# Decoder trunk on eight cores: a new table that places the pieces of five engine programs

### Which function is being tuned?

```python
def trunk_layer(x, pe, ...):
    h = rmsnorm(x, g_pre_mix)
    proj = h @ w_in                                  # q | k | v | u, 1024 -> 1280
    q, k = rope(q, pos), rope(k, pos)
    attn = sink_attention(q, k_all, v_all, ...)      # window 128, 8 query heads, 2 kv heads
    pooled = pool_mix(u_ext, pos, pool_w, pool_scale)
    mix = concatenate([rmsnorm(attn, g_attn), rmsnorm(pooled, g_pool)]) @ w_out
    x = x + rmsnorm(mix, g_post_mix)
    ff = square(relu(rmsnorm(x, g_pre_mlp) @ w_up)) @ w_down       # 1024 -> 4096 -> 1024
    x = x + rmsnorm(ff, g_post_mlp)
    return x + sigmoid(x @ w_ple_gate + b_ple_gate) * (pe @ w_ple), ...
```

### Which lines change?

Every entry of `PLAN` gets new numbers (they are also listed in another order, which has no effect by itself). The sorted list is another one, so each of the five engine programs holds the same instructions, with the same buffers and waits, in another order, and the blocks of the ring are fetched in the order that follows from it.

In group 0, `v` moves on TensorE from ahead of the eight `qk` pieces to behind the third, `pmm` moves in among the last `qk` and `cmP` from ahead of the three `pv` to behind them. On ScalarE `esk` (the exponential of the sinks, 128x4) moves from behind `cpr` to ahead of the second `pe`, and `cpr` from there to behind the second `ps`. On GpSimd the five `cm` casts are issued ahead of the `oe` sums, no longer behind them. On TensorE `dm` of group 4 moves from between the two halves of `up` of group 5 into its `down`.

```diff
 
 PLAN = {
-    ("tab", 0, 0): (141.37, 0.0), ("xm", 0, 0): (281.28, 0.0), ("xr", 0, 0): (-85.34, 0.0), ("v", 0, 0): (727.16, 0.0),
-    ("ve", 0, 0): (146.96, 0.0), ("k", 0, 0): (648.77, 0.0), ("kr", 0, 0): (207.77, 0.0), ("cmP", 0, 0): (841.07, 0.0),
-    ("cpr", 0, 0): (179.36, 0.0), ("cmA", 0, 0): (1368.84, 0.0), ("car", 0, 0): (1690.92, 0.0),
...
-    ("ct", 0, 0): (270.48, 1.21), ("ct", 0, 1): (251.72, 0.27), ("out", 0, 0): (1460.16, 0.95),
-    ("oe", 0, 0): (1710.47, 0.35), ("m3", 0, 0): (1744.1, 2.3), ("m4", 0, 0): (1764.37, 0.12),
...
-    ("tn", 0, 0): (3734.07, 0.41), ("tn", 0, 1): (3762.62, 1.77), ("qk", 0, 0): (751.07, 2.13),
-    ("ex", 0, 0): (127.75, 3.35), ("mk", 0, 0): (157.27, 0.02), ("pv", 0, 0): (958.54, 0.38),
...
-    ("esk", 0, 0): (616.18, 0.0), ("pwp", 0, 0): (234.97, 0.0), ("wpl", 0, 0): (2171.69, 0.0),
...
-    ("tbs", 0, 0): (91.84, 0.0), ("tbc", 0, 0): (94.77, 0.0), ("cm", 0, 0): (1727.95, 0.65),
-    ("tab", 1, 0): (1669.86, 0.0), ("xm", 1, 0): (964.45, 0.0), ("xr", 1, 0): (1425.83, 0.0),
...
-    ("m5", 4, 0): (6077.62, 0.0), ("hr", 4, 0): (6073.47, 0.0), ("dm", 4, 0): (8086.72, 0.0),
...
-    ("down", 5, 2): (8234.12, 0.4), ("down", 5, 3): (8313.04, 1.08),
...
+    ("cm", 0, 0): (1053.7753, 44.4036), ("cmA", 0, 0): (1242.4424, 0.0), ("cmA", 1, 0): (2251.4508, 0.0),
...
+    ("cmA", 5, 0): (6830.2573, 0.0), ("cmP", 0, 0): (1164.9013, 0.0), ("cmP", 1, 0): (2228.4685, 0.0),
...
+    ("cmP", 5, 0): (6569.0407, 0.0), ("cpr", 0, 0): (976.035, 0.0), ("cpr", 1, 0): (2092.6963, 0.0),
...
+    ("dm", 2, 0): (5505.4061, 0.0), ("dm", 3, 0): (7082.2978, 0.0), ("dm", 4, 0): (8454.9293, 0.0),
...
+    ("down", 5, 0): (8299.2728, 9.4842), ("down", 5, 1): (8452.8223, 1.6728), ("down", 5, 2): (8467.0703, 2.5261),
+    ("down", 5, 3): (8640.1197, 11.2034), ("esk", 0, 0): (93.9239, 0.0), ("ex", 0, 0): (80.7562, 0.3951),
...
+    ("m2", 5, 0): (7598.0881, 0.0), ("m3", 0, 0): (1717.889, 5.5499), ("m3", 1, 0): (2740.4287, 6.7044),
...
+    ("oe", 5, 0): (6851.222, 1.9388), ("old", 0, 0): (7226.601, 0.0), ("out", 0, 0): (1536.9939, 16.7995),
...
+    ("ps", 4, 0): (5378.4832, 34.2858), ("ps", 5, 0): (6681.4237, 19.8921), ("pv", 0, 0): (1034.9631, 3.757),
...
+    ("qk", 0, 0): (943.7074, 4.5276), ("qk", 1, 0): (2181.3269, 8.88), ("qk", 2, 0): (3196.7136, 13.3776),
...
+    ("v", 0, 0): (952.9664, 0.0), ("v", 1, 0): (2082.1408, 0.0), ("v", 2, 0): (2749.7614, 0.0),
...
+    ("xm", 1, 0): (1217.5029, 0.0), ("xm", 2, 0): (2303.9606, 0.0), ("xm", 3, 0): (3938.9575, 0.0),
...
 }
```

More of the change, by code:

```diff
@@ L73 @@
 PLAN = {
-    ("tab", 0, 0): (141.37, 0.0), ("xm", 0, 0): (281.28, 0.0), ("xr", 0, 0): (-85.34, 0.0), ("v", 0, 0): (727.16, 0.0),
-    ("ve", 0, 0): (146.96, 0.0), ("k", 0, 0): (648.77, 0.0), ("kr", 0, 0): (207.77, 0.0), ("cmP", 0, 0): (841.07, 0.0),
-    ("cpr", 0, 0): (179.36, 0.0), ("cmA", 0, 0): (1368.84, 0.0), ("car", 0, 0): (1690.92, 0.0),
[3 rows of a table removed]
-    ("ue", 0, 0): (101.83, 2.51), ("pool", 0, 0): (211.29, 1.01), ("pmm", 0, 0): (766.93, 0.11),
[4 rows of a table removed]
-    ("xb", 0, 0): (3665.6, 5.38), ("gate", 0, 0): (3683.19, 0.23), ("gate", 0, 1): (3691.29, 0.04),
[5 rows of a table removed]
@@ L91 @@
-    ("down", 0, 0): (3212.16, 15.63), ("down", 0, 1): (3446.22, 4.67), ("down", 0, 2): (3496.6, 0.02),
-    ("down", 0, 3): (3497.47, 0.05), ("hs", 0, 0): (-168.53, 0.0), ("hm", 0, 0): (477.38, 0.0),
-    ("hx", 0, 0): (-52.83, 0.0), ("hh", 0, 0): (92.89, 0.0), ("hkr", 0, 0): (186.95, 0.0),
-    ("esk", 0, 0): (616.18, 0.0), ("pwp", 0, 0): (234.97, 0.0), ("wpl", 0, 0): (2171.69, 0.0),
-    ("wpp", 0, 0): (3691.85, 0.0), ("so", 0, 0): (2130.84, 0.0), ("old", 0, 0): (8348.9, 0.0),
-    ("tbs", 0, 0): (91.84, 0.0), ("tbc", 0, 0): (94.77, 0.0), ("cm", 0, 0): (1727.95, 0.65),
@@ L97 @@
-    ("tab", 1, 0): (1669.86, 0.0), ("xm", 1, 0): (964.45, 0.0), ("xr", 1, 0): (1425.83, 0.0),
-    ("v", 1, 0): (2039.18, 0.0), ("ve", 1, 0): (1942.47, 0.0), ("k", 1, 0): (1875.84, 0.0),
-    ("kr", 1, 0): (1784.23, 0.0), ("cmP", 1, 0): (2223.92, 0.0), ("cpr", 1, 0): (2067.09, 0.0),
-    ("cmA", 1, 0): (2245.2, 0.0), ("car", 1, 0): (2133.86, 0.0), ("m2", 1, 0): (2703.36, 0.0),
[3 rows of a table removed]
-    ("pool", 1, 0): (1854.75, 0.03), ("pmm", 1, 0): (2201.04, 0.97), ("pe", 1, 0): (2014.64, 1.51),
[4 rows of a table removed]
-    ("gate", 1, 0): (4961.85, 0.38), ("gate", 1, 1): (4969.39, 3.38), ("tn", 1, 0): (4671.38, 0.62),
[5 rows of a table removed]
@@ L115 @@
[L115 to L118, removed]
[14 rows of a table removed]
-    ("re", 2, 1): (4864.2, 2.58), ("down", 2, 0): (5110.54, 0.14), ("down", 2, 1): (5258.42, 2.75),
@@ L134 @@
[L134 to L137, removed]
[14 rows of a table removed]
-    ("re", 3, 1): (5992.05, 1.92), ("down", 3, 0): (5981.03, 7.8), ("down", 3, 1): (6405.83, 7.24),
-    ("down", 3, 2): (6489.71, 5.89), ("down", 3, 3): (6697.46, 0.82), ("tab", 4, 0): (4937.62, 0.0),
@@ L154 @@
-    ("xm", 4, 0): (5089.63, 0.0), ("xr", 4, 0): (5085.42, 0.0), ("v", 4, 0): (5189.07, 0.0),
-    ("ve", 4, 0): (5213.03, 0.0), ("k", 4, 0): (5159.9, 0.0), ("kr", 4, 0): (5194.76, 0.0),
-    ("cmP", 4, 0): (5287.22, 0.0), ("cpr", 4, 0): (5259.44, 0.0), ("cmA", 4, 0): (5345.76, 0.0),
[14 rows of a table removed]
-    ("re", 4, 1): (7402.46, 0.09), ("down", 4, 0): (7735.73, 0.0), ("down", 4, 1): (7894.82, 1.41),
-    ("down", 4, 2): (7911.96, 0.15), ("down", 4, 3): (7934.67, 0.56), ("tab", 5, 0): (6117.2, 0.0),
-    ("xm", 5, 0): (5931.66, 0.0), ("xr", 5, 0): (6047.93, 0.0), ("v", 5, 0): (6373.09, 0.0),
@@ L174 @@
-    ("ve", 5, 0): (6440.9, 0.0), ("k", 5, 0): (6037.78, 0.0), ("kr", 5, 0): (6197.31, 0.0),
-    ("cmP", 5, 0): (6582.49, 0.0), ("cpr", 5, 0): (6539.32, 0.0), ("cmA", 5, 0): (6763.78, 0.0),
[14 rows of a table removed]
-    ("re", 5, 1): (7909.83, 0.38), ("down", 5, 0): (8138.22, 1.27), ("down", 5, 1): (8205.2, 0.02),
-    ("down", 5, 2): (8234.12, 0.4), ("down", 5, 3): (8313.04, 1.08),
+    ("car", 0, 0): (1286.5058, 0.0), ("car", 1, 0): (2254.5007, 0.0), ("car", 2, 0): (3468.1367, 0.0),
+    ("car", 3, 0): (4487.6359, 0.0), ("car", 4, 0): (5551.0299, 0.0), ("car", 5, 0): (6734.786, 0.0),
@@ new lines @@
+    ("cm", 0, 0): (1053.7753, 44.4036), ("cmA", 0, 0): (1242.4424, 0.0), ("cmA", 1, 0): (2251.4508, 0.0),
+    ("cmA", 2, 0): (3455.9789, 0.0), ("cmA", 3, 0): (4389.4401, 0.0), ("cmA", 4, 0): (5478.6385, 0.0),
+    ("cmA", 5, 0): (6830.2573, 0.0), ("cmP", 0, 0): (1164.9013, 0.0), ("cmP", 1, 0): (2228.4685, 0.0),
+    ("cmP", 2, 0): (3281.2058, 0.0), ("cmP", 3, 0): (4371.6598, 0.0), ("cmP", 4, 0): (5353.7462, 0.0),
+    ("cmP", 5, 0): (6569.0407, 0.0), ("cpr", 0, 0): (976.035, 0.0), ("cpr", 1, 0): (2092.6963, 0.0),
@@ new lines @@
+    ("cpr", 2, 0): (3453.0476, 0.0), ("cpr", 3, 0): (4354.6481, 0.0), ("cpr", 4, 0): (5500.258, 0.0),
[6 rows of a table added]
+    ("dm", 5, 0): (8742.5557, 0.0), ("down", 0, 0): (3202.5961, 14.6602), ("down", 0, 1): (3442.7346, 2.4594),
+    ("down", 0, 2): (3473.0933, 1.4804), ("down", 0, 3): (3496.9863, 0.0292), ("down", 1, 0): (4011.5228, 37.426),
+    ("down", 1, 1): (4283.3297, 7.3736), ("down", 1, 2): (4334.6103, 5.9122), ("down", 1, 3): (4375.0208, 1.309),
+    ("down", 2, 0): (5075.2339, 0.3746), ("down", 2, 1): (5264.8184, 2.7588), ("down", 2, 2): (5284.6019, 3.6458),
@@ new lines @@
+    ("down", 2, 3): (5385.552, 0.5643), ("down", 3, 0): (6287.9737, 0.5144), ("down", 3, 1): (6383.4357, 13.3682),
+    ("down", 3, 2): (6485.2247, 14.5401), ("down", 3, 3): (6715.5399, 14.9691), ("down", 4, 0): (7975.4708, 1.1576),
+    ("down", 4, 1): (8049.6568, 4.083), ("down", 4, 2): (8067.3507, 4.0689), ("down", 4, 3): (8122.9353, 5.2872),
+    ("down", 5, 0): (8299.2728, 9.4842), ("down", 5, 1): (8452.8223, 1.6728), ("down", 5, 2): (8467.0703, 2.5261),
+    ("down", 5, 3): (8640.1197, 11.2034), ("esk", 0, 0): (93.9239, 0.0), ("ex", 0, 0): (80.7562, 0.3951),
[6 rows of a table added]
@@ new lines @@
+    ("gate", 0, 1): (3669.1384, 9.114), ("gate", 1, 0): (4828.7247, 12.6422), ("gate", 1, 1): (4939.2253, 28.9258),
+    ("gate", 2, 0): (5539.5291, 15.7327), ("gate", 2, 1): (5627.3684, 3.4202), ("gate", 3, 0): (7458.9598, 0.1077),
+    ("gate", 3, 1): (7569.5508, 11.8127), ("gate", 4, 0): (8751.4707, 4.0936), ("gate", 4, 1): (8932.3727, 27.3065),
+    ("gate", 5, 0): (9015.3837, 585.9711), ("gate", 5, 1): (10941.59, 11819.258), ("h", 0, 0): (-934.582, 10.4504),
[25 rows of a table added]
+    ("oe", 5, 0): (6851.222, 1.9388), ("old", 0, 0): (7226.601, 0.0), ("out", 0, 0): (1536.9939, 16.7995),
@@ new lines @@
+    ("out", 1, 0): (2344.1693, 5.2662), ("out", 2, 0): (3465.6579, 0.0211), ("out", 3, 0): (4430.0071, 28.2559),
+    ("out", 4, 0): (5532.2817, 0.9328), ("out", 5, 0): (7148.5368, 28.1369), ("pa", 0, 0): (206.9995, 8.5136),
[8 rows of a table added]
+    ("pmm", 1, 0): (2184.9377, 11.5609), ("pmm", 2, 0): (2907.1056, 100.4024), ("pmm", 3, 0): (4312.8148, 4.1343),
+    ("pmm", 4, 0): (5269.4954, 4.5886), ("pmm", 5, 0): (6497.4776, 14.0746), ("pn", 0, 0): (206.673, 0.1672),
```

(8 more changed lines are left out.)

### What does the profiler show before the change?

How to read it: one execution, slowest core, us unless ns; L and a number is a source line. 1 busy time by engine, 2 the same in 40 slices (tenths; PEclk the granted TensorE clock), 3 DMA queues, 4 the chain that set the end, 5 groups by cost and what they waited for, 6 DMA issues and landing times.

```text
span 905.5 us, 17317 instructions; the slowest of 8 cores (902.3 to 905.5 us)
## 1 busy us (share of the span) xinstructions
PE 801.9 (89%) x5136; PEld 470.5 (52%) x5136; DVE 441.9 (49%) x908; ACT 407.8 (45%) x851; POOL 388.6 (43%) x452
## 2 busy tenths in 40 slices
PE   2655957799788999999899999899999899999987
PEld 0232522455345555655456555556665556668854
DVE  4773885589442053763454594335673324203214
ACT  3145344554544455245545245654444634324423
POOL 4044466246516656024685124654423732310434
PEclk9865976999989999999999999999999999999999
DMA  8999799899968678514586513486435575558983
GB/s 163 192 209 242 181 108 113 233 185 212 214 210 213 203 250 254 189 47 146 198 269 219 201 48 140 160 274 212 178 102 186 163 249 205 208 189 286 304 245 118
DMA packets 28201, 174.69 MB, mean 193 GB/s; under 512 B 4496, under 2 KB 5776, under 8 KB 10128
## 3 DMA queue, kind: packets, MB, share of 16 engines
q1 hardware_dynamic: 20944, 138.58, 45.4%
q0 software_dynamic: 6880, 34.93, 23.5%
q10 hardware_dynamic: 288, 0.08, 0.1%
HBM read 174.95 MB, written 32.90 MB: 230 GB/s over the span
## 4 chain that ended last, share of the span: by engine, by line
PE 75%; DVE 8%; issue 5%; ACT 5%; POOL 4%; DMA 2%; DVEq 0%; ACTq 0%; SPq 0%; POOLq 0%
PE ps L856 26%; PE ps L841 24%; PE ps L821 6%; PE ps L867 5%; PE ps L663 3%; PE ps L632 3%; PE ps L733 2%; PE ps L677 2%; POOL accP L622 2%; DMA xH<-xin 2%; DVE rt L1240 1%; PE ps L877 1%; DMA ring<-scr_dn 1%; PE ps L760 1%; DVE mixb L1328 1%
## 5 line engine op out<-in xcount | busy, mean ns | idle before, releaser
L856 PE MATMUL ps<-h1T,ring 128*128 128x384 bf16 (+1 forms) x1536 | 247.1, 319 | 1.7 <-DMA ring<-scr_dn 1.7
L841 PE MATMUL ps<-rot,ring 128*128 128x384 bf16 (+1 forms) x1440 | 223.0, 316 | 0.8 <-ACT hr L1042 0.7
L856 PEld LDWEIGHTS ps<-h1T,ring 128*128 128x128 bf16 x1536 | 148.5, 98 | 96.9 <-issue 16.2
L841 PEld LDWEIGHTS ps<-rot,ring 128*128 128x128 bf16 x1440 | 140.6, 98 | 81.8 <-issue 2.6
L1348 DVE TENSOR_TENSOR h1T<-hr 128x384 bf16<-128x384 bf16 (+1 forms) x192 | 84.3, 451 | 161.8 <-ACT hr L1042 161.3
L1042 ACT ACTIVATE hr<-ps 128x384 bf16<-128x384 f32 (+1 forms) x192 | 89.9, 473 | 110.3 <-PE ps L841 80.5
L622 POOL TENSOR_TENSOR accP<-accP,sq 128x384 f32<-128x384 f32 (+1 forms) x102 | 100.1, 981 | 65.7 <-ACT sq L895 53.5
L622 POOL TENSOR_TENSOR accB<-accB,sq 128x384 f32<-128x384 f32 (+1 forms) x42 | 41.1, 980 | 189.0 <-ACT sq L895 187.9
L867 PE MATMUL ps<-rot,ring 128*128 128x384 bf16 (+1 forms) x384 | 69.0, 321 | 4.2 <-DVE th L1359 1.9
L1441 POOL TENSOR_TENSOR xbuf<-xbuf,mixb 128x384 f32<-128x384 f32 (+1 forms) x48 | 46.7, 1004 | 50.4 <-DVE mixb L1328 50.4
L1359 DVE SCALAR_TENSOR_TENSOR th<-th,ps 128x384 f32<-128x384 f32 (+1 forms) x48 | 25.5, 532 | 73.3 <-ACT th L1072 73.2
(11 more groups left out here) (183 smaller groups left out, 982.6 us busy)
## 6 DMA issues: line engine op xcount, KB each, us to landing
ring<-scr_dn SPq DMA_DIRECT2D x43, 1024.0 KB, 5.7
ring<-scr_up SPq DMA_DIRECT2D x40, 1024.0 KB, 5.7
ring<-scr_gate SPq DMA_DIRECT2D x10, 1024.0 KB, 5.6
ring<-scr_out SPq DMA_DIRECT2D x9, 1024.0 KB, 5.8
y<-ff POOLq DMA_DIRECT2D x20, 384.0 KB, 5.3
xbuf<-xin SPq DMA_DIRECT2D x4, 1536.0 KB, 10.2
ring<-w_up POOLq DMA_DIRECT2D x5, 1024.0 KB, 12.4
scr_up<-ring SPq DMA_DIRECT2D x5, 1024.0 KB, 13.6
```

Source lines behind the costliest of these rows:

```text
L841: last = e.matmul(ps[:, mlp_bank((kind, g, i)), 0:M], lhsT=buf[:, k * 512 + (i % 4) * 128:k * 512 + (i % 4) * 128 + 128], rhs=rot_of(g, M) ...
L856: last = e.matmul(ps[:, bank, 0:M], lhsT=buf[:, k * 128:(k + 1) * 128], rhs=h1T[:, k, 0:M], start=(k == 0), stop=(k == 31))
```

### How fast was the old version?

| | |
|---|---|
| time, median of 3 runs | 908.22 us (906.96 to 908.6) |
| profiled execution, slowest core | span 905.5 us (all cores 902.3 to 905.5 us) |
| TensorE (PE) busy | 801.9 us, 89% |
| VectorE, ScalarE, GpSimd busy | 441.9, 407.8, 388.6 us |
| chain that ended last | PE 75%, DVE 8%, issue 5%, ACT 5%, POOL 4%, DMA 2% |
| DMA | 174.69 MB, mean 193 GB/s |

### What did the forecast say?

TensorE was taken to bound the middle, with gains left at the start and in the tail: 908.2 - 1.8 - 1 - 1.5 = 903.9 us, predicted as 904 us, range 897.5 to 911 us.

### What happened to the run time?

Run time went up by 0.72%.

The changed kernel takes 913.85 us (median of 5 runs) where the kernel before takes 907.32 us in the same comparison: ratio 1.0072, 95% interval 1.0056 to 1.0089. It is slower by about 6.5 us. The prediction was 904 us. In some executions of any of these kernels the cores of one die run at a lower granted clock (0.84 to 0.85 in one of the five runs here, which took 985.13 us); such runs stand in the medians in us, but the ratios leave them out.

The account below looks back on a forecast made before the run.

Parts of the forecast that it names:

- the middle can win at most 3 us: Middle, 452 to 632 us: TensorE busy 176.7 of 180 us, so a new order wins about 3 us at best.
- Nothing is added, and the busy time of every engine should stay: Whole kernel: no work is added and each engine's busy time stays as before; no time counted for it.
- Setting the v projection among the scores: Start, group 0: v's 1.79 us fills waits for exponentials and leaves the path; 1.8 us gained.
- the earlier exponential of the sinks: Start: VectorE's wait for it goes, but little is on the path, as input sums also hold the norms; 1 us.
- The 13.1 us wait: Start: VectorE waits 13.1 us for the exponential of the sinks, behind the pooling norm; predicted to go, gaining 1 us.
- Finer interleaving of masks and sums in groups 1 and 2, and the tail: Groups 1 and 2 and the tail: 1.5 us together, estimated from the idle time there.
- the three gains of 1.8, 1 and 1.5 us: v among the scores, the earlier sinks exponential, and finer interleaving with the tail, subtracted from 908.2 us.
- The rival: DMA queue: five earlier casts delay the fourth up block; 8 us late gives about 912 us; chance of slower overall 0.26.
- The late weight block that the prediction feared: Fourth up block, cast near 98 us, wanted near 175 us: slack expected to absorb delay; 8 us late gives about 912 us.
- The prediction's second way: Full middle: a misplaced piece, each microsecond of wait showing in the time; no size; chance of slower overall 0.26.

### Why was the prediction wrong?

The main cause of the measured outcome: in two places of the full middle the new table puts residual pieces of one group of tiles ahead of the first square of the MLP of the group before it: all eight of group 3, and five of group 4. (A residual piece is a multiply on VectorE whose product GpSimd adds to the residual.) GpSimd then has a backlog of additions that wait for nothing, and in these two places the VectorE square, whose two operands both lie in SBUF, does not get through while they follow each other: it lasts 5.06 and 4.63 us where the median is 0.36. TensorE finishes the same work 6.8 to 8.0 us later across the first place and 3.2 to 6.1 us across the second. With GpSimd alone held back for these squares and VectorE's order left as changed, the ratio to the kernel before fell from 1.0072 to 0.9969; with the residual pieces set back among the squares, to 0.997. Moving only these pieces ahead in the kernel before made it 9.9 us slower (917.98 us against 908.08).

- **What bounds the kernel, and the step that failed.** That TensorE bounds the middle, busy for 176.7 of 180 us, was right. The failed step is what was drawn from it: that the middle can win at most 3 us went into the sum as if it could not lose more either, and the prediction said "Nothing is added, and the busy time of every engine should stay". The two places in the middle cost 9 us by the ratios, and VectorE's busy time went from 441.9 to 455.4 us with the same instructions; the two long squares are 9.0 us of that. The order of two engines that feed each other changes how long single instructions last.
- **The start.** Setting the v projection among the scores was to win 1.8 us, the earlier exponential of the sinks 1 us. The 13.1 us wait did go. But the pooling matmuls were set among the scores as well, and TensorE waits there for the pooling on VectorE (9.7 us on the slowest core). With equal work done, the new order is 2.9 us later at the first output projection, not 2.8 us earlier. The prediction judged single pieces that moved and left out what moved with them.
- **Groups 1 and 2 and the tail.** Finer interleaving of masks and sums in groups 1 and 2, and the tail, were put at 1.5 us together. Between 97 and 308 us the new order won 14 us at the median. The direction was right and the size nearly ten times too small; most of this went again in the two places above.
- **The forecast number.** With GpSimd's additions held the ratio of 0.9969 stands for 904.5 us where the kernel before takes 907.32, right beside the forecast of 904. That is luck: it is made of a loss of 2.9 us at the start, a gain of 14 us behind it and later losses, and not of the three gains of 1.8, 1 and 1.5 us that were added up.
- **The rival.** The earlier casts from DRAM to DRAM were named as the strongest way to a slower time, at 912 us. The time came out near that, and the mechanism is refuted: with these casts put back alone the changed kernel took 926.07 us, about 11 us more by the ratios (1.019 against 1.0072). Issued early, they clear the way for the load of group 2's input, on which ScalarE, and behind it TensorE, stands (19.55 us to landing with late casts, 11.91 and 7.59 us with early ones). The late weight block that the prediction feared cost little: TensorE waited 0.2 to 4.0 us for an `up` block, by core, not 8. The prediction's second way, a misplaced piece in the full middle, was the right one; it got one sentence, no place and no time, though the new table itself shows that all eight residual pieces of group 3 now stand ahead of the first square of group 2.
- **The cores.** The profiled execution of the changed kernel spans 901.7 to 912.3 us, and the slowest core is the time. Behind the place where ScalarE needs that load, one core is 12.9 us ahead of the kernel before and another 2.1 us, and ScalarE waited for the load for 1.2 us on the fastest core of all and for 5.5 us on the slowest. The load does not explain all of the spread: on core 3 it took 7.41 us, and that core still ended at 912.1 us. The prediction worked with one core.

The Trainium skill has the contention itself: "SBUF — State Buffer", section "Who interferes with whom", says that a VectorE instruction with two SBUF inputs contends with a GpSimd instruction that reads SBUF, and that one with at most one SBUF input, outside the modes that use two ports, does not. The traces agree on both: squares from two SBUF operands lasted up to 5.06 us on the slowest core, and in a run where the squares read one operand from PSUM, twelve of them lasted 0.545 to 0.555 us under the same additions. The same page of the Trainium skill says in "Summary: rules for kernel authors" that the second of the two to issue blocks until the first finishes. Here the measurement decides: the square waited through the addition that ran and then through five more in group 2, four more in group 3, all of which began after it, at 0.7 to 1 us each.

Not settled: why the square loses each hand-over in these places, when elsewhere it waits for one addition only. In the kernel before (core 6), squares from 473.02 us on got in between back-to-back additions:

```profile
468.82 8.17 POOL L1441 TENSOR_TENSOR xbuf<-xbuf,mixb 128x384 f32<-128x384 f32 x8 [1.67 <-DVE mixb L1328]
...
470.92 2.18 DVE L1328 SCALAR_TENSOR_TENSOR mixb<-mixb,gcol,ps 128x384 f32<-128x384 f32 x4
...
473.02 4.18 DVE L1348 TENSOR_TENSOR h1T<-hr 128x384 bf16<-128x384 bf16 x4
```

Four squares in 4.18 us, some 1.05 us each. In the changed kernel the long ones are both the first square of a group, right behind a residual multiply, but that alone does not decide it. The square at 473.02 us stands right behind a multiply too. And with the residual pieces moved ahead in the kernel before, the first square of group 2 lasted 4.73 us, that of group 3 only 0.35 us, though it too came right behind a multiply, amid seven additions back to back. So a run of ready additions can hold a square up, and does not always. The 2.9 us that are lost by the first output projection, and 3.7 us that the median loses between 612 us and the end, were not taken apart by a run either.

### What carries over to other kernels?

When an order table changes, list for each full stretch what now stands directly ahead of the piece that feeds TensorE, and what the other engines have ready at that moment; a full engine can gain only its idle time but can lose any amount. Do not let VectorE run far ahead of GpSimd just before it has a short instruction with two SBUF operands to do: set the producing pieces among the squares, or make the additions wait for the first squares; either took 1% off this kernel. Compare two orders at points of equal work, core by core; the median loss at each cut points at the place, where a page of averages shows only a percent.

### What did the runs show of the hardware?

- A VectorE `TENSOR_TENSOR` of 128x384 bf16 from two SBUF operands, 0.36 us by itself, lasted 5.06 us under a run of ready GpSimd additions, and ended about 0.2 us behind the last of them. The same square with one operand in PSUM took 0.55 us under the same run. Waits that made GpSimd stand still for 0.45 us in that run of additions removed the stall. It is not a rule for every such place: an equally placed square took 0.35 us.
- Five casts from DRAM to DRAM, issued some 20 us earlier, had landed when a 1.5 MB input load was issued: it took 7.6 us on the fastest and 11.9 us on the slowest core, and 19.6 us where the casts were still under way. That changed the kernel by about 11 us.
